# Attention outputs turned into rows by transposes, with the two halves of V added afterwards on VectorE

### What does this kernel compute?

```python
def window_gqa(q, k, v, sink, rel_bias):      # 8 heads of 64, 2 key/value heads, blocks of 128 queries
    ...
    m = jnp.maximum(jnp.max(s, axis=-1, keepdims=True), sink_l)
    e = jnp.exp(s - m)
    denom = jnp.sum(e, axis=-1, keepdims=True) + jnp.exp(sink_l - m)
    pr = (e / denom).astype(v.dtype)
    o = jnp.einsum('bnhgqk,bnkhd->bnqhgd', pr, vb)
    return o.reshape(B, S, A_OUT)

def mla(c_q, c_kv, k_rope, positions, g_cq, g_ckv, w_uq, w_ukv):   # 8 heads of 64, all 1024 keys
    ...
        pr = jax.nn.softmax(s, axis=-1).astype(v.dtype)
        return jnp.einsum('bhqk,bkhd->bqhd', pr, v)

# in reference():
    y = jnp.concatenate([rms_norm(ya, g_out_a[i]), rms_norm(yb, g_out_b[i])], axis=-1)
    x = x + y @ w_out[i]
```

### What was edited?

Each 128 x 128 piece of `ot` is turned by a transpose against the full identity, which gives 128 columns instead of 64 and fills the whole bank. The high and low halves now lie beside each other in the rows. VectorE copies the high half from PSUM to `yo`, adds the low half from PSUM to it, and multiplies by the reciprocal in SBUF. The bank is released after the sum; the store waits for the product.

```diff
--- before.py
+++ after.py
@@ -456,6 +456,7 @@
         w_hi_ready, w_lo_ready, col_ready, hi_ready, lo_ready, prod_ready, prod_free, sq_ready, rstd_ready, lsq_ready = sems(
             nc, ctx, *["mx_" + n for n in ("w_hi_ready", "w_lo_ready", "col_ready", "hi_ready", "lo_ready", "prod_ready",
                                            "prod_free", "sq_ready", "rstd_ready", "lsq_ready")])
+        copied, scaled_out = sems(nc, ctx, "mx_copied", "mx_scaled_out")
         v_hi, v_lo, newton, scaled = sems(nc, ctx, "mx_v_hi", "mx_v_lo", "mx_newton", "mx_scaled")
         sink_ready, s_ready, score_ready, m_ready, nm_ready, dif_ready, p_ready, es_ready, tot_ready, rden_ready = sems(
             nc, ctx, *["mx_" + n for n in ("sink_ready", "s_ready", "score_ready", "m_ready", "nm_ready", "dif_ready", "p_ready",
@@ -483,7 +484,7 @@
 
             def store(i):
                 n, g = steps[i]
-                sp.wait_ge(out_done, i + 1)
+                sp.wait_ge(scaled_out, i + 1)
                 sp.dma_start(y[n * P:(n + 1) * P, g * GA * DH:(g + 1) * GA * DH], yo[:, i % YR, :]).then_inc(stored[i % YR], 16)
 
             load_tile(0)
@@ -608,7 +609,7 @@
                     return
                 pe.wait_ge(ot_copied, i + 1)
                 for j in range(GA):
-                    last = pe.matmul(op[:, j * DH:(j + 1) * DH], ot[:, j * P:(j + 1) * P], stack_eye[:, :], start=True, stop=True)
+                    last = pe.transpose(op[:, j * P:(j + 1) * P], ot[:, j * P:(j + 1) * P], ident[:, :])
                 last.then_inc(out_ready, 1)
 
             pe.wait_ge(gain_in, 48)
@@ -966,9 +967,13 @@
                 dve.wait_ge(rden_ready, i + 1)
                 if i >= YR:
                     dve.wait_ge(stored[i % YR], 16 * (i // YR))
-                dve.tensor_tensor(yo[:, i % YR, :].rearrange("p (j d) -> p j d", j=GA),
-                                  op[:, 0:GA * DH].rearrange("p (j d) -> p j d", j=GA),
-                                  rden[:, i, :].unsqueeze(2).to_broadcast([P, GA, DH]), ALU.mult).then_inc(out_done, 1)
+                out = yo[:, i % YR, :].rearrange("p (j d) -> p j d", j=GA)
+                both = op[:, :].rearrange("p (j a d) -> p j a d", j=GA, a=2)
+                dve.tensor_copy(out, both[:, :, 0, :]).then_inc(copied, 1)
+                dve.wait_ge(copied, i + 1)
+                dve.tensor_tensor(out, out, both[:, :, 1, :], ALU.add).then_inc(out_done, 1)
+                dve.wait_ge(out_done, i + 1)
+                dve.tensor_tensor(out, out, rden[:, i, :].unsqueeze(2).to_broadcast([P, GA, DH]), ALU.mult).then_inc(scaled_out, 1)
 
             dve.memset(values[NBUCKET:NBUCKET + 1, :], NEG).then_inc(masked, 1)
             dve.wait_ge(gcol_turned, 1)
@@ -1101,6 +1106,7 @@
          k_products, k_rotated) = sems(
             nc, ctx, *["la_" + n for n in ("small_in", "w_in", "chain", "reduced", "trig_ready", "lat_ready", "lat_hi_ready",
                                            "lat_lo_ready", "w_hi_ready", "w_lo_ready", "k_products", "k_rotated")])
+        copied, scaled_out = sems(nc, ctx, "la_copied", "la_scaled_out")
         block = ctx.enter_context(nc.Block())
 
 
@@ -1131,7 +1137,7 @@
             sp.dma_start(raw_ukv, w_ukv).then_inc(w_in, 16)
             sp.sem_inc(yo_free, 1)
             with sp.Fori(0, PAIRS) as i:
-                sp.wait_ge(out_done, i * NG + NG)
+                sp.wait_ge(scaled_out, i * NG + NG)
                 sp.dma_start(y[:, bass.ds(i * (2 * DV) + HA * DH, 2 * DV)].rearrange("(t p) d -> p t d", p=P),
                              yo[:, :, :, :].rearrange("p t h d -> p t (h d)")).then_inc(stored, 16)
                 sp.wait_ge(stored, i * 16 + 16)
@@ -1211,7 +1217,7 @@
                 if not (isinstance(i, int) and i == 0 and g == 0):
                     pe.wait_ge(out_done, i * NG + g)
                 for j in range(G4):
-                    done = pe.matmul(outp[:, j * DV:(j + 1) * DV], ot[:, j * P:(j + 1) * P], stack_eye[:, :], start=True, stop=True)
+                    done = pe.transpose(outp[:, j * P:(j + 1) * P], ot[:, j * P:(j + 1) * P], ident[:, :])
                 done.then_inc(out_ready, 1)
 
             def latent_columns(t):
@@ -1453,8 +1459,13 @@
                 dve.wait_ge(out_ready, i * NG + g + 1)
                 if g == 0:
                     dve.wait_ge(yo_free, i + 1)
-                dve.tensor_tensor(yo[:, first_tile:first_tile + G4, h, :], outp[:, 0:G4 * DV].rearrange("p (j d) -> p j d", j=G4),
-                                  rden[:, group].unsqueeze(2).to_broadcast([P, G4, DV]), ALU.mult).then_inc(out_done, 1)
+                out = yo[:, first_tile:first_tile + G4, h, :]
+                both = outp[:, :].rearrange("p (j a d) -> p j a d", j=G4, a=2)
+                dve.tensor_copy(out, both[:, :, 0, :]).then_inc(copied, 1)
+                dve.wait_ge(copied, i * NG + g + 1)
+                dve.tensor_tensor(out, out, both[:, :, 1, :], ALU.add).then_inc(out_done, 1)
+                dve.wait_ge(out_done, i * NG + g + 1)
+                dve.tensor_tensor(out, out, rden[:, group].unsqueeze(2).to_broadcast([P, G4, DV]), ALU.mult).then_inc(scaled_out, 1)
 
             done = [0]
```

### What did one profiled run look like?

How to read it: one execution, slowest core, us unless ns; L and a number is a source line. 1 busy time by engine, 2 the same in 40 slices (tenths; PEclk the granted TensorE clock), 3 DMA queues, 4 the chain that set the end, 5 groups by cost and what they waited for, 6 DMA issues and landing times. The chain is left out here.

```text
span 1212.1 us, 16410 instructions
## 1 busy us (share of the span) xinstructions
PE 1044.2 (86%) x5483; PEld 873.9 (72%) x5483; DVE 738.8 (61%) x1148; ACT 709.3 (59%) x1219; POOL 229.2 (19%) x592
## 2 busy tenths in 40 slices
PE   7999997668999999993999855599999999956996
PEld 5888886556878888873878743487787787734884
DVE  6454555346676776754443367268888888735554
ACT  7556555356776777754432244357777777636654
POOL 3633331040202111000000044113122222110000
PEclk9999999678999999996999759799999999987998
DMA  8210000010000000008332278369999999929343
GB/s 285 88 32 27 27 15 9 18 44 1 1 1 19 1 17 1 18 1 292 127 139 105 87 286 315 124 220 396 377 379 396 377 393 380 390 54 346 123 141 120
DMA packets 80254, 186.94 MB, mean 154 GB/s; under 512 B 7182, under 2 KB 17433, under 8 KB 80194
## 3 DMA queue, kind: packets, MB, share of 16 engines
q1 hardware_dynamic: 74128, 169.30, 37.6%
q0 software_dynamic: 4608, 16.78, 5.4%
q10 hardware_dynamic: 1458, 0.11, 0.1%
HBM read 156.79 MB, written 31.47 MB: 155 GB/s over the span
## 5 line engine op out<-in xcount | busy, mean ns | idle before, releaser
L2121 DVE TENSOR_TENSOR ex_w_lo<-ex_raw,ex_w_hi 128x2048 fp32r<-128x2048 f32 x90 | 202.4, 2289 | 53.6 <-ACT ex_w_hi L2069 53.6
L2069 ACT ACTIVATE ex_w_hi<-ex_raw 128x2048 fp32r<-128x2048 f32 x90 | 167.8, 1907 | 12.0 <-PE ex_gp L2006 8.7
L1308 ACT ACTIVATE la_pt_hi<-la_turned 128x512 fp32r<-128x512 f32 x128 | 70.9, 595 | 49.6 <-PE la_turned L1190 48.7
L1444 DVE TENSOR_TENSOR la_pt_lo<-la_turned,la_pt_hi 128x512 fp32r<-128x512 f32 x128 | 82.4, 685 | 27.8 <-ACT la_pt_hi L1308 27.3
L1436 DVE TENSOR_REDUCE la_mx<-la_score 128x1 f32<-128x1024 f32 x64 | 77.6, 1213 | 4.2 <-PE la_score L1181 4.2
L1300 ACT ACTIVATE la_probs<-la_score,la_nm 128x1024 f32<-128x1024 f32 x64 | 71.6, 1119 | 8.1 <-DVE la_nm L1438 8.0
L1190 PE MATMUL la_turned<-ident,la_probs 128*128 128x128 f32 x512 | 70.6, 277 | 5.3 <-DVE la_qk_lo L1431 3.2
L1190 PEld LDWEIGHTS la_turned<-ident,la_probs 128*128 128x128 f32 x512 | 59.3, 144 | 17.4 <-DVE la_qk_lo L1431 6.7
L559 PE MATMUL mx_prod<-mx_w_hi,mx_xT_hi 128*128 128x512 f32 (+2 forms) x192 | 71.3, 371 | 0.0
L561 PE MATMUL mx_prod<-mx_w_hi,mx_xT_lo 128*128 128x512 f32 (+2 forms) x192 | 66.3, 345 | 0.0
L560 PE MATMUL mx_prod<-mx_w_lo,mx_xT_hi 128*128 128x512 f32 (+2 forms) x192 | 66.2, 345 | 0.0
(11 more groups left out here) (321 smaller groups left out, 2926.3 us busy)
## 6 DMA issues: line engine op xcount, KB each, us to landing
ex_raw<-in_w_e_gate_dram SPq DMA_DIRECT2D x32, 1024.0 KB, 12.2
ex_raw<-in_w_e_up_dram SPq DMA_DIRECT2D x32, 1024.0 KB, 12.7
ex_raw<-in_w_e_down_dram SPq DMA_DIRECT2D x32, 1024.0 KB, 11.9
mx_rows<-in_x_dram SPq DMA_DIRECT2D x8, 512.0 KB, 3.6
oq_rows<-y SPq DMA_DIRECT2D x8, 512.0 KB, 5.9
oq_w_raw<-in_w_out_dram SPq DMA_DIRECT2D x16, 256.0 KB, 9.0
op_res<-in_x_dram SPq DMA_DIRECT2D x8, 512.0 KB, 4.3
x_acc<-op_xo SPq DMA_DIRECT2D x8, 512.0 KB, 2.8
```

The costliest lines, as they stand in the source:

```text
L1308: act.activation(pt_hi[:, g % 2, 4 * b:4 * b + 4, j * P:(j + 1) * P], bank(u, b, last)[:, :].rearrange("p (k q) -> p k q", k=4), ACT.Copy) ...
L1444: dve.tensor_tensor(here(pt_lo), bank(u, b, last)[:, :].rearrange("p (k q) -> p k q", k=4), view32(here(pt_hi)), ALU.subtract).then_inc(lo ...
L2069: act.activation(w_hi[:, u, :], raw[:, u, :], ACT.Copy).then_inc(hi_ready[u], 1)
L2121: dve.tensor_tensor(w_lo[:, u, :], raw[:, u, :], view32(w_hi[:, u, :]), ALU.subtract).then_inc(lo_ready[u], 1)
```

### What were the times without the change?

| | |
|---|---|
| median of 3 runs | 1212.18 us (1211.74 to 1214.55) |
| the profiled execution's own time | 1214.19 us |
| its span in the profile | 1212.1 us |
| busy over the span | PE 1044.2, DVE 738.8, ACT 709.3, POOL 229.2 us |
| latent stage, 270 to 500 us | PE 223.68, DVE 160.36, ACT 163.35 us busy, granted clock 0.98 |
| windowed stage, 60 to 200 us | PE 132.18, DVE 74.63, ACT 81.96 us busy, granted clock 1.00 |
| end of the windowed stage, 200 to 250 us | PE 27.59, DVE 20.33, ACT 19.68 us busy, granted clock 0.70 |
| TensorE's records for the turned rows | L611 x128 and L1214 x128 |

### What was expected?

The prediction took TensorE to pace both attention stages where the change acts. Gains of 5 us (latent) and 4 us (windowed), less 2 and 1 us at the stages' ends, gave about 6 us: 1206 us, range 1197 to 1216 us.

### Faster or slower?

The kernel now needs 0.54% more time.

| | before | with the change |
|---|---|---|
| median of 20 runs | 1211.74 us (1208.82 to 1216.32) | 1219.66 us (1211.82 to 1226.49) |
| ratio | | 1.0054, 95% interval 1.0036 to 1.0072 |
| profiled execution, its span | 1212.1 us | 1217.5 us |
| TensorE, VectorE busy | 1044.2, 738.8 us | 1032.1, 766.1 us |
| mean granted clock | 0.930 | 0.931 |

The kernel is slower by 0.54%, some 6.5 us; differences of whole times in the text are the ratio times the median before, which need not be the difference of the two medians (7.9 us here). The page after, first part: TensorE lost 12.1 us of busy time and VectorE gained 27.3 us.

The account below looks back on a forecast made before the run.

Parts of the forecast that it names:

- TensorE's saving, about 0.5 us a group and at most 17 us: Both attention stages: four transposes (about 0.4 us) replace eight matmul records (0.94 us) per group, 32 groups.
- VectorE's extra work, 0.9 us a group: Both attention stages: one 0.42 us product becomes copy, sum and product with two waits on itself; 29 us in all.
- The next maximum moves by 0.9 us less 0.5 us, which the gap before the next splits absorbs: Groups where VectorE waits for the rows first: the later maximum costs nothing; nearly back-to-back groups may lose their gain.
- the latent stage, which was forecast to gain 5 us: Latent stage: 16 groups gain 0.5 us each, 8 us, less 3 us for a third to a half of them.
- The first group of a windowed tile gains nothing since its bank comes free later: Windowed stage: the accumulator's bank comes free 0.45 us later, after the sum, cancelling the first group's gain in each tile.
- The second group's 4 us: Windowed stage: each tile's second group keeps its 0.5 us saving, 8 times, 4 us in all.
- The ends: Windowed stage's end, a chain through VectorE without projections between groups, loses 2 us; latent stage's end under 1 us.
- The strongest way to the other side: Nearly every group: VectorE's extra 0.9 us in the loop, 32 groups lose 0.4 us net, 1225 us; slower: chance 0.14.

### Why was the prediction wrong?

The forecast was 1206 us, a gain of 6 us; the change measured 1219.66 us against 1211.74 us, a ratio of 1.0054 (1.0036 to 1.0072), that is 6.5 us slower.

**The main cause.** The change takes 0.4 to 0.5 us a group off TensorE and puts 0.92 us a group on VectorE, and both lie on the same loop: TensorE's rows, VectorE's scaling and the next maximum, ScalarE's exponential, TensorE's next transposes. With the transposes and a single product on VectorE (the low halves left out) the kernel took 1198.75 us, ratio 0.9878: 14.8 us less. With the old matmuls and three operations on VectorE it took 1233.22 us, ratio 1.0172: 20.9 us more. The sum, 6.1 us, is the measured loss of 6.5 us within the intervals. From the third to the last maximum of the latent stage the two measured 5.9 us less and 9.0 us more, and the change 3.2 us more.

**TensorE's saving, about 0.5 us a group and at most 17 us: right.** A group of rows in the latent stage keeps TensorE 0.49 and 0.43 us where it took 0.94 and 0.84 us, and the transposes alone gave 14.8 of the 17 us. The Trainium skill, page "Perfetto Trace Analysis", section "Transposes", asks that logical transposes be done as transposes and not as standard matmuls; the run with the transposes alone agrees, with 14.8 us less, though it leaves out the sum of the halves that the matmul also made.

**VectorE's extra work, 0.9 us a group: right**, at 0.92 us. That it costs 29 us of VectorE's time was right as well; 21 us of it reached the kernel's time.

**"The next maximum moves by 0.9 us less 0.5 us, which the gap before the next splits absorbs": the step that failed.** The shift was as said: the maximum behind each group of rows came 0.4 to 0.5 us later against the kernel before. But the slack was looked for at the wrong place. The idle time ahead of the splits (VectorE's making of the low parts) is a wait for ScalarE's high parts. These need TensorE's transposes of the probabilities, these the exponential, and that the maximum, so a later maximum is passed on through the gap, and what the gap gives back is only a part. From 290 to 545 us ScalarE's waits for the maximum went from 4.6 to 17.6 us, and TensorE's waits for the probabilities from 1.3 to 6.7 us. TensorE was busy 223.68 of 230 us from 270 to 500 us before; that said what paced it then, not how much later the probabilities might come. Two steps behind the sixth group of rows there was no room: matmuls start 0.23 us apart there, and the transposes of the probabilities started 0.41 us behind the last of them before (409.94 to 410.35) and 1.34 us after (413.42 to 414.76). Behind the fifth group, where VectorE had waited 1.67 us for the rows, it was 0.23 us before (393.39 to 393.62) and 0.40 us after (397.05 to 397.45): there the room was almost enough.

The sizes in the latent stage, pair by pair of heads, from first maximum to first maximum: 68.20 us before and 68.69 us after in the second and 68.22 and 68.73 us in the third, where each of the four groups shifted the maxima by 0.5 us and two later steps with projections gave 1.5 us of it back; in the last pair, without projections, none was, and 55.60 us became 57.68 us. So the latent stage, which was forecast to gain 5 us, lost 3.2 us between its first and its last maximum and 1.7 us behind it; its whole length grew by 5.7 us, of which 0.8 us lie ahead of the first maximum in code that is the same. With the change in that stage alone the kernel took 1218.43 us, ratio 1.0029 (1.0009 to 1.0049).

**The first group of a windowed tile gains nothing since its bank comes free later: right. The second group's 4 us: wrong.** From the third to the eleventh group the stage took 106.95 us (88.53 to 195.48) against 106.50 us before. In 60 to 195 us the wait for the bank grew from 3.1 to 5.4 us, and a new one of 1.7 us, 5 times, came up: TensorE's scores for VectorE's maxima, which stand behind the second group's three operations in VectorE's program. With the change in this stage alone, the stage ended 3.5 us later in the profile (its end moved over 3.2 us in the four profiles in which it was not changed), and the kernel took 1214.64 us, ratio 1.0013 (0.9998 to 1.0028).

**The ends: right in sign, but too small for the latent stage.** The end of the windowed stage, forecast to lose 2 us, lost 2.7 us from the eleventh group on (195.14 to 239.31 us before, 195.48 to 242.34 us after). Four profiles without a change there took 43.3 to 45.4 us for it, so its own loss lies between 1.5 and 3.6 us. The latent stage's end, forecast under 1 us, lost 1.7 us from its last maximum on (12.58 us before, 14.27 us after), and 3.6 us with the change in the latent stage alone (16.17 us). Part of that is the clock: the last wait for probabilities grew from 1.33 to 2.25 us, and behind it TensorE ran at half speed for a while, with a mean granted clock over this end of 0.88 and 0.79 where it was 1.00 before. With the extra work on VectorE alone the same wait was 2.25 us too, but the clock stayed at 1.00 and the end took 13.88 us; no run tells why.

**The strongest way to the other side** was named as VectorE's extra time in the loop of maximum, exponential and transposes in nearly every group, with all 32 groups losing 0.4 us, 13 us in all. The mechanism is what happened, at half that size.

**The order on VectorE is part of the cause, not all of it.** With the change in the latent stage alone and its rows done behind the next maximum, first to last maximum fell from 262.30 to 255.08 us, and from the third maximum on from 253.68 to 246.44 us. The old rows in that order took 246.31 us from the third maximum on. So even there the transposes gain nothing in this stage: TensorE then waits 3.8 us before turning queries and keys and 0.8 us before turning probabilities, for low parts that VectorE makes later. The Trainium skill, page "Perfetto Trace Analysis", section "Optimization Strategies", says to work on the engine that blocks when the matmul engine waits for others; the change did the reverse of that. The trace agrees: in the latent stage TensorE's waits for the probabilities and for the low parts went from 2.2 to 10.4 us.

**What stays open.** Whether the extra operations would cost less between the two splits of a step was not run. By how much each stage's loss shows in whole times is only known to the intervals given; the 20 runs with the change also spread more (1211.82 to 1226.49 us) than those before (1208.82 to 1216.32 us), with a mean granted clock from 0.937 in the shortest to 0.926 in the longest. No run tells why.

### What carries over to other kernels?

An engine that is 97% busy paces a stage only as long as its inputs come in time; before work is moved from it to another engine, read how late each of its inputs may come, and follow it from the moved work to the first instruction of the busy engine that needs it. Here that was rows, maximum, exponential, transposes, with no room at all behind some groups. Price both sides of a trade by the same rule, and measure each alone: 15 us off TensorE and 21 us on VectorE gave the outcome within a microsecond, closer than their intervals promise. Worked out in full as if both were on the path, 17 and 29 us, they would have given the right sign and twice the loss. And where an engine's program puts an output's last operation ahead of the input of the next round, the other order is worth a try: with the old rows it cut 4.2 us from the third to the last maximum of the latent stage (2.7 us of the stage to its end; the kernel's ratio, 0.9984 with 0.9962 to 1.0005, does not show it).

### What was not expected of the hardware?

Two operations of VectorE, each of 0.42 us, where the second waits on the first, start 0.46 us apart (410.73, 411.19, 411.64 in the changed kernel); the next maximum, which has no such wait, starts 0.34 us after the product (411.64 to 411.98). So of the 0.92 us that a group gained, two waits of VectorE on itself are 0.24 us, as an estimate: no run has these three operations without the waits, and the maximum is another kind of operation. The Trainium skill, page "VectorE: DVE Perf Modes", section "The DRAIN you can't avoid", says of eight copies in a row that a semaphore between them costs nothing extra; here the starts are 0.12 us further apart where there is a wait, and what is measured here decides. The same page, in its section "Rules for kernel authors", tells to minimise the number of operations, and with that this case agrees: three small operations in place of one took 1.26 us instead of 0.34 us to the next start.

The transposes did not lower the granted clock over the kernel: its mean was 0.930 before, 0.931 with the change and 0.931 with the transposes alone. A mean can hide a stretch, though: behind the last maximum of the latent stage it was 1.00 before and with the transposes alone, and 0.88 with the change, after TensorE had waited 2.25 us.
